# One score head of layer 1 moved: head 6 of the first half is asked for and ranked ahead of the second half's projections, head 7 inside the second attention

## The chip, the cores and the metric

The kernel runs on one core of a Trainium2 chip, in float32. The metric is device time in microseconds for one execution. TensorE (PE) multiplies, VectorE (DVE) ranks and accumulates, ScalarE (ACT) evicts PSUM and evaluates functions, GpSimd (POOL) looks up indices and issues gathers, SyncE (SP) issues the weight loads.

## The reference, cut to what matters

Two layers over 512 tokens of width 1024. Layer 0 mixes with a convolution, layer 1 with causal stick-breaking attention of 16 heads. Each is followed by a product-key expert layer (PEER):

```python
q = (hf @ w_q).reshape(T, PEER_HEADS, 2, PEER_DQH)          # 8 heads, two halves of 128
s = einsum('thcd,hcnd->thcn', q, sub_keys)                  # 128 scores each
top_s, top_i = lax.top_k(s, 16)                             # top 16 of each half
best_s, best_c = lax.top_k(all 256 sums, 16)                # top 16 of the sums
experts = i1 * 128 + i2 ; gates = softmax(best_s)           # 128 experts a token
y = sum_k gelu(u_tab[e_k] . x) * gate_k * v_tab[e_k]
```

Before each sub-layer the tokens are RMS-normed, scaled and shifted.

## The kernel before, in words

The tokens are taken in two halves of 256. In each half a "chunk" is a 1024 x 256 block of weights against the half: 16 matmuls of 128x256 into one of the two PSUM banks `acc`, from one of the two slots of `weights`. The list `CHAIN` (L84) fixes the order of all chunks; SP loads them by it, and `NUMBER` gives each chunk its bank, its slot and its semaphore counts, so every engine follows that one order. Each engine's program is written out by hand in its own function and waits on semaphores only.

For each of a half's 8 PEER heads the work goes round four engines. PE does the head's chunk (`by_channel("pk", ...)`, L719); ACT copies the query out (`take_q`, L1399); PE scores it against the keys (`score`, four matmuls, L858); ACT copies the scores out (`take_scores`, L1403); DVE ranks them (`rank`, L1753 to L1783), and marks places (`choose`, L1722; a head's places are marked inside the next head's `rank`, or in `mark_places`); POOL turns places into keys (`look_up`, L617 to L631). `select` issues the chunks and scores of a range of heads.

The stretch in question is layer 1, first half ranked while the second half is projected and attended:

1. PE: `select(1, 0, range(FIRST))` with `FIRST = 6`, so heads 0 to 5 of the first half; then the ten chunks `REST` of the second half's query, key and value projections (`project`, L719 and L711; ACT takes them at L1323).
2. `second_attention`: 8 pairs of heads. PE writes the logits of pair 0 (L973), then does one `pk` chunk, head `FIRST`, while ACT takes the sigmoids of pair 0 (L1368, which wait until POOL has looked up the heads so far, since they share SBUF room); then PE, ACT, POOL (`mask_past`, L643) and DVE (a scan L1688 and a product L1694) go round for each pair.
3. `attention_out`: PE scores head 6, then does four output chunks (L711); DVE adds each to the residual `x` (L1633, L1636) and ranks head 6 between the first ones.
4. The norm of the second half: ACT squares `x` (L1210) and takes the root (L1211), DVE the reciprocal (L1596), ACT scales 128 tokens at a time (L1214), PE transposes them (L748), ACT evicts them with scale and shift (L1275). PE does the chunk of head 7 of the first half (L719) ahead of the transposes and its score between the two; ACT copies query and scores in between, DVE ranks head 7.
5. `select(1, 1)`: the 8 heads of the second half; then `peer(1)`, two rounds over all experts: the first half densely by PE (L1075, L1084), the second half by gathers that DVE accumulates (L1815, L1833).

The first layer has a norm of the same form in front of its own first half's heads, with neither a chunk nor a score in it.

Of the kernel before, what the change touches and what calls it, by code (L numbers as in the profile page):

```python
# [61 lines left out]
for _name, _n in (("c", KB), ("g_mix", DEPTH * KB), ("g_ffn", DEPTH * KB), ("b_in", 2 * KB), ("w_dw", KB * WIDTH),  # L62
# [18 lines left out]
REST = [_i for _i in QKV if _i not in AMID]  # L81

FIRST = 6
CHAIN = ([("glu", 0, h, i) for h in range(2) for i in range(8)] +  # L84
         [(c, 0, h, i) for c, h, k in (("out", 0, range(4)), ("pk", 0, range(FIRST)), ("out", 1, range(4)),
                                       ("pk", 0, range(FIRST, 8)), ("pk", 1, range(8))) for i in k] +
         [(c, 1, h, i) for c, h, k in (("qkv", 0, BEGIN), ("out", 0, range(4)), ("qkv", 1, AMID), ("pk", 0, range(FIRST)),
                                       ("qkv", 1, REST), ("pk", 0, (FIRST,)), ("out", 1, range(4)),
                                       ("pk", 0, range(FIRST + 1, 8)), ("pk", 1, range(8))) for i in k])
NUMBER = {_c: _n for _n, _c in enumerate(CHAIN)}  # L90


# [68 lines left out]
def build(nc, a, out):  # L161
    with ExitStack() as ctx:
# [119 lines left out]
        turned = [acc[0], acc[1], mid[1]]  # L282
        UNITS = 2 * HEADS

        AFTER = FIRST

        PROJECTED = ((0, 1), (2,), (3, 4), (5,), (6, 7), (8,), (), ())

# [400 lines left out]
        def _(pe):  # L689
# [25 lines left out]
            def by_channel(stage, l, h, i):  # L715
                w, to = chunk_in(stage, l, h, i)
                for c in range(2):
                    for k in range(KB):
                        last = nc.tensor.matmul(to[:, c * HALF:(c + 1) * HALF], w[:, k * NC + c * P:k * NC + (c + 1) * P],  # L719
                                                columns_of[h][:, k, :], start=k == 0, stop=k == KB - 1)  # L720
                last.then_inc(acc_full, 1)
# [242 lines left out]
            def second_attention():  # L964
                pe.wait_ge(acc_free, free("qkv", 1, 1, QKV[-1]))

                def logits(pair):
                    if pair:
                        pe.wait_ge(sigs_ready, UNITS + 4 * pair)
                    for tt in range(2):  # L970
                        for e in range(2):
                            rows = slice(e * HD, (e + 1) * HD)
                            nc.tensor.matmul(out_e[2 * e + tt][:, 0:keys_seen(tt)], q_t[rows, pair, tt * P:(tt + 1) * P],  # L973
                                             keys_t[rows, pair, 0:keys_seen(tt)], start=True, stop=True,
                                             tile_position=(e * HD, 0)).then_inc(z_full, 1)

                def weights_t(pair):
                    for e in range(2):
                        for tt in range(2):
                            unit = 4 * pair + 2 * e + tt  # L980
                            pe.wait_ge(a_ready, UNITS + unit + 1)
                            if unit >= 3:
                                pe.wait_ge(a_t_ready, UNITS + unit - 2)
                            for j in range(keys_seen(tt) // P):
                                last = nc.tensor.transpose(turned[unit % 3][:, j * P:(j + 1) * P],
                                                           beta_of[pair % 2][:, e, tt, j * P:(j + 1) * P], ident[:, :])
                            last.then_inc(a_t_full, 1)

                def pair_out(pair):
                    pe.wait_ge(a_t_ready, UNITS + 4 * pair + 4)  # L990
                    if pair:
                        pe.wait_ge(o_ready, PAIRS + pair)
                    for j in range(TILES):
                        q0 = 0 if j < TILES - 1 else P
                        for e in range(2):
                            last = nc.tensor.matmul(mid[0][e * HD:(e + 1) * HD, q0:HALF],
                                                    values[:, j, pair * P + e * HD:pair * P + (e + 1) * HD],
                                                    a_t_of[pair % 2][:, e, j, q0:HALF], start=j == 0, stop=j == TILES - 1,
                                                    tile_position=(0, e * HD))
                    last.then_inc(o_full, 1)  # L1000

                logits(0)
                by_channel("pk", 1, 0, FIRST)
                for pair in range(PAIRS):
                    if pair + 1 < PAIRS:
                        logits(pair + 1)
                    if pair:
                        pair_out(pair - 1)
                    else:
                        pe.wait_ge(acc_free, free("pk", 1, 0, FIRST))  # L1010
                    weights_t(pair)
                pair_out(PAIRS - 1)

            def attention_out(h, between={}):
                if h:
                    pe.wait_ge(o_ready, (h + 1) * PAIRS - 1)
                    score(1, 0, FIRST, mid[1])
                pe.wait_ge(o_ready, (h + 1) * PAIRS)
                for i in range(4):
                    if i in between:  # L1020
                        between[i]()
                    by_token("out", 1, h, i, lambda k, tt: q_t[:, k, tt * P:(tt + 1) * P])
# [163 lines left out]
            normed_columns(1, 1, 0)  # L1186
            project(1, 0, 1)
            norm(1, 0, 1, lambda: project(1, 0, 2))
            select(1, 0, range(FIRST))
            score(1, 0, FIRST - 1)  # L1190
            for i in REST:
                project(1, i % 4, i // 4)
            second_attention()
            attention_out(1)
            by_channel("pk", 1, 0, PH - 1)
            norm(1, 1, 1, lambda: score(1, 0, PH - 1, out_e[0]))
            normed_columns(1, 1, 1)
            select(1, 1, between={2: lambda: back(1, 0), 4: lambda: back(1, 1)})
            peer(1)
# [2 lines left out]
        def _(act):  # L1202
# [158 lines left out]
            def second_attention():  # L1361
# [21 lines left out]
                    nc.scalar.activation(q_t[:, pair, :], mid[0][:, 0:HALF], ACT.Copy).then_inc(o_ready, 1)  # L1383


                act.wait_ge(looked_up, PK[1, 0] + FIRST)
                sigmoids(0)
                take_q(1, 0, FIRST)
                for pair in range(PAIRS):
                    if pair + 1 < PAIRS:  # L1390
                        sigmoids(pair + 1)
# [175 lines left out]
            spread_rows(1, range(2, 4), out_e[2:4])  # L1567
            squares(1, 0, 1)
            norm(1, 0, 1, lambda: (take(1, 0, 1), take(1, 0, 2)))
            select(1, 0, range(FIRST))  # L1570
            for i in REST:
                take(1, i % 4, i // 4)
            second_attention()
            take_scores(1, 0, FIRST, mid[1])
            squares(1, 1, 1)
            norm(1, 1, 1, None, (1, 0, PH - 1), (1, 0, PH - 1, out_e[0]))
            select(1, 1, between={2: lambda: take_back(1, 0), 3: lambda: exps(1, 0), 4: lambda: take_back(1, 1)})
            peer(1)

# [7 lines left out]
        def _(dve):  # L1587
# [453 lines left out]
            residual(1, 0, 2)  # L2041
            residual(1, 0, 3)
            reciprocal_root(1, 0, 1)
            for head in range(FIRST):
                rank(1, 0, head)

            mark_places(1, 0, FIRST - 1)
            attention(1)
            residual(1, 1, 0)
            rank(1, 0, FIRST, lambda: residual(1, 1, 1), True)  # L2050
            residual(1, 1, 2)
            residual(1, 1, 3)
            reciprocal_root(1, 1, 1)
            rank(1, 0, PH - 1)
            less_best(1, 0)
            for head in range(PH):
                rank(1, 1, head)
# [56 lines left out]
```

## Time and profile before

| | us |
|---|---|
| timed, median of 3 | 3086.51 |
| timed, lowest and highest | 3085.02, 3087.64 |
| profiled execution, its own time | 3081.3 |
| its span, first to last instruction | 3079.6 |
| PE busy | 2875.1 |
| DVE busy | 2277.6 |
| POOL busy | 1531.0 |

Starts in the rows further down are microseconds from the span's start. An arrow in brackets gives the idle time of the engine just before the row and what ended it.

### The profile page before, as it was taken

Reading aid. Unit: us, or ns where it says so; the run is one execution under the profiler, and the core shown is the slowest. Engines: PE = TensorE matmul, PEld = TensorE weight load, DVE = VectorE, ACT = ScalarE, POOL = GpSimd, SP = SyncE. Lnnn points to the kernel's source line nnn. Section 1 sums busy time; section 2 is a strip of 40 time slices with the busy share of each in tenths; the row PEclk is TensorE's granted clock in tenths of the full one; section 3 lists DMA queues with packets and bytes.
Section 4 is the critical chain, followed back from the end, with each engine's and each line's share of the span. In section 5 each row is a group of like instructions: output and inputs, shape, how many; then the busy total and the mean of one; then the engine's idle time right before and its main releaser. Section 6 shows DMA issues by size and latency. Waiting matters only on the chain.

```text
span 3079.6 us, 44116 instructions
## 1 busy us (share of the span) xinstructions
PE 2875.1 (93%) x12838; PEld 2079.9 (68%) x12838; DVE 2277.6 (74%) x4871; ACT 528.3 (17%) x1326; POOL 1531.0 (50%) x1695
## 2 busy tenths in 40 slices
PE   7998988999999999999788998789999999999997
PEld 5776768777666666666576867677766666655554
DVE  3999798888878755555583755998878788666666
ACT  2123216000000000000233153161000000000001
POOL 0001457555546644442351442585555556776774
PEclk9998989999999999999899999999999999999999
DMA  8553553999999999998784322338999999999998
GB/s 329 222 201 142 187 209 111 360 407 400 407 404 394 409 409 382 380 380 318 274 285 171 140 83 83 110 110 327 402 395 409 404 407 409 410 410 410 410 410 314
DMA packets 242645, 956.34 MB, mean 311 GB/s; under 512 B 26937, under 2 KB 27113, under 8 KB 224874
## 3 DMA queue, kind: packets, MB, share of 16 engines
q0 software_dynamic: 147456, 536.94, 45.0%
q1 hardware_dynamic: 95082, 418.12, 35.4%
q8 instruction: 49, 0.80, 0.1%
q14 instruction: 58, 0.48, 0.0%
HBM read 952.85 MB, written 2.10 MB: 310 GB/s over the span
## 4 chain that ended last, share of the span: by engine, by line
PE 61%; DMA 10%; issue 8%; DVE 7%; POOL 3%; ACT 2%; another core or an unknown queue 1%; POOLq 0%; DVEq 0%; ACTq 0%
PE acc L1075 21%; PE out_e L1084 20%; DMA v_rows<-in_pk_v,idx_now 8%; PE acc L719 8%; PE mid L1065 4%; PE acc L711 3%; POOL v_rows L551 2%; DVE mod_rows L1833 2%; PE mid L1056 1%; POOL u_rows L545 1%; DVE scratch L1865 1%; PE acc L1056 1%; DMA u_rows<-in_pk_u,idx_now 1%; PE mid L858 1%
## 5 line engine op out<-in xcount | busy, mean ns | idle before, releaser
L1084 PE MATMUL out_e<-weights,mod_rows 128*128 128x512 f32 x2048 | 930.0, 597 | 32.8 <-DVE mod_rows L1901 29.0
L1075 PE MATMUL acc<-h_t,weights 128*128 128x256 f32 x4096 | 930.5, 380 | 0.0
L1075 PEld LDWEIGHTS acc<-h_t,weights 128*128 128x128 f32 x4096 | 780.9, 191 | 218.2 <-issue 122.8
L551 POOL DMA_INDIRECT v_rows<-in_pk_v,idx_now x512 | 600.1, 1172 | 568.8 <-DVE mod_rows L1833 438.1
L1833 DVE SCALAR_TENSOR_TENSOR mod_rows<-v_rows,dots_acts,mod_rows 128x1024 f32<-128x1024 f32 x512 | 657.7, 1285 | 144.4 <-DMA v_rows<-in_pk_v,idx_now 127.5
L545 POOL DMA_INDIRECT u_rows<-in_pk_u,idx_now x512 | 548.1, 1071 | 303.5 <-issue 145.4
L1084 PEld LDWEIGHTS out_e<-weights,mod_rows 128*128 128x128 f32 x2048 | 381.4, 190 | 426.3 <-issue 372.4
L1815 DVE SCALAR_TENSOR_TENSOR u_rows<-u_rows,h_rows 128x1024 f32<-128x1024 f32 x512 | 621.6, 1223 | 41.6 <-DMA u_rows<-in_pk_u,idx_now 37.7
L1901 DVE TENSOR_TENSOR mod_rows<-mod_rows,region 128x256 f32<-128x256 f32 x256 | 110.3, 431 | 376.2 <-ACT mod_rows L1482 303.8
L1482 ACT ACTIVATE mod_rows<-acc 128x256 f32<-128x256 f32 x256 | 97.4, 384 | 1306.2 <-PE acc L1075 754.3
L617 POOL CAST top_f<-top_i 128x64 f32<-128x64 uint32 x32 | 7.7, 240 | 528.3 <-DVEq L1773 523.3
L719 PE MATMUL acc<-h_t,weights 128*128 128x256 f32 x1024 | 235.9, 391 | 12.7 <-ACT h_t L1275 8.4
L719 PE MATMUL acc<-u_rows,weights 128*128 128x256 f32 x1024 | 228.3, 382 | 3.5 <-ACT u_rows L1275 2.6
L719 PEld LDWEIGHTS acc<-h_t,weights 128*128 128x128 f32 x1024 | 199.1, 196 | 46.9 <-ACT h_t L1275 9.2
L719 PEld LDWEIGHTS acc<-u_rows,weights 128*128 128x128 f32 x1024 | 194.8, 192 | 31.1 <-ACT u_rows L1275 2.8
L1654 DVE SCALAR_TENSOR_TENSOR region<-region,cols 128x256 f32<-128x256 f32 x480 | 191.1, 480 | 0.1
L1065 PEld LDWEIGHTS mid<-scratch 128*128 128x128 f32 x1024 | 124.0, 192 | 7.0 <-issue 3.9
L1065 PE MATMUL mid<-scratch 128*128 128x64 f32 x1024 | 121.7, 272 | 2.0 <-DVE scratch L1854 2.0
L711 PE MATMUL acc<-weights,region 128*128 128x256 f32 x512 | 114.9, 384 | 3.4 <-DVE x L1636 2.9
L711 PEld LDWEIGHTS acc<-weights,region 128*128 128x128 f32 x512 | 97.4, 192 | 23.2 <-issue 9.3
L540 POOL CAST idx_now<-pick_idx 128x8 int32 (+1 forms) x128 | 72.2, 564 | 46.1 <-DVE u_rows L1815 29.8
L1056 PE MATMUL mid<-scratch 128*128 128x128 f32 x512 | 66.8, 285 | 19.6 <-DVE scratch L1869 19.5
(259 smaller groups left out, 2343.8 us busy)
## 6 DMA issues: line engine op xcount, KB each, us to landing
weights<-in_u_t SPq DMA_DIRECT2D x256, 512.0 KB
weights<-in_pk_v SPq DMA_DIRECT2D x256, 512.0 KB
weights<-in_pk SPq DMA_DIRECT2D x32, 1024.0 KB
v_rows<-in_ada SPq DMA_DIRECT2D x30, 1024.0 KB, 7.3
weights<-in_w_qkv SPq DMA_DIRECT2D x24, 1024.0 KB
weights<-in_w_in SPq DMA_DIRECT2D x16, 1024.0 KB
weights<-in_ada SPq DMA_DIRECT2D x8, 1024.0 KB, 4.9
weights<-in_w_out SPq DMA_DIRECT2D x8, 1024.0 KB
```

What stands on the lines that cost most here:

```text
L545: nc.gpsimd.indirect_dma_start(u_rows[:, r, :], None, a["pk_u"], bass.IndirectOffsetOnAxis(ap=idx_now[:, 0, par, r:r + 1], axis=0)).then_i ...
L551: nc.gpsimd.indirect_dma_start(v_rows[:, r % VR, :], None, a["pk_v"], bass.IndirectOffsetOnAxis(ap=idx_now[:, 1, par, r:r + 1], axis=0)).t ...
L711: last = nc.tensor.matmul(to[:, tt * NC:(tt + 1) * NC], lhs(k, tt), w[:, k * NC:(k + 1) * NC], start=k == 0 and bias is None, stop=k == KB ...
L719: last = nc.tensor.matmul(to[:, c * HALF:(c + 1) * HALF], w[:, k * NC + c * P:k * NC + (c + 1) * P], columns_of[h][:, k, :], start=k == 0, ...
L1056: last = nc.tensor.matmul(first_banks[n % 2][t // 4][:, t % 4 * NK:(t % 4 + 1) * NK], twos[:, t, :], ones[:, first:first + 2, :].rearrange ...
L1065: last = nc.tensor.matmul(mid[s][:, t * ROUND:(t + 1) * ROUND], hot2[:, s, t, :], hot1[:, s, t, :], start=True, stop=True)
L1075: last = nc.tensor.matmul(acc[s][:, 0:HALF], weights[:, s, k * P:(k + 1) * P], h_t[:, k, :], start=k == 0, stop=k == KB - 1)
L1084: last = nc.tensor.matmul(out_e[2 * tt + c][:, :], e_act[:, s, tt * P:(tt + 1) * P], weights[:, s, D + c * 512:D + (c + 1) * 512], start=F ...
L1654: steps.behind(stt_op(out=to, in0=seen, scalar=tap, in1=to, op0=ALU.mult, op1=ALU.add))
L1815: stt_op(out=u_rows[:, r, :], in0=u_rows[:, r, :], scalar=1.0, in1=h_rows[:, q % 2, :], op0=ALU.mult, op1=ALU.mult, accum_out=dots[:, bass ...
L1833: stt_op(out=y, in0=v_rows[:, r % VR, :], scalar=acts[:, bass.ds(b * BATCH + r, 1)], in1=y, op0=ALU.mult, op1=ALU.add).then_inc(v_used, 1)
L1901: tt_op(e_now, e_now, gate, ALU.mult).then_inc(e_act_ready, 1)
```

## The change

`FIRST` stays 6 for layer 0. In layer 1 the new `LAST_HEAD = 7` takes its place: head 6 is asked for, scored and ranked with heads 0 to 5, ahead of the ten `REST` chunks; head 7 takes the place that head 6 had in the attention and the output; the norm of the second half holds no chunk and no score. The number of instructions of each kind is the same.

```diff
+LAST_HEAD = PH - 1
...
-         [(c, 1, h, i) for c, h, k in (("qkv", 0, BEGIN), ("out", 0, range(4)), ("qkv", 1, AMID), ("pk", 0, range(FIRST)),
-                                       ("qkv", 1, REST), ("pk", 0, (FIRST,)), ("out", 1, range(4)),
-                                       ("pk", 0, range(FIRST + 1, 8)), ("pk", 1, range(8))) for i in k])
+         [(c, 1, h, i) for c, h, k in (("qkv", 0, BEGIN), ("out", 0, range(4)), ("qkv", 1, AMID), ("pk", 0, range(LAST_HEAD)),
+                                       ("qkv", 1, REST), ("pk", 0, (LAST_HEAD,)), ("out", 1, range(4)), ("pk", 1, range(8))) for i in k])
...
-        AFTER = FIRST
+        AFTER = LAST_HEAD
...
-                by_channel("pk", 1, 0, FIRST)
+                by_channel("pk", 1, 0, LAST_HEAD)
...
-                        pe.wait_ge(acc_free, free("pk", 1, 0, FIRST))
+                        pe.wait_ge(acc_free, free("pk", 1, 0, LAST_HEAD))
...
-                    score(1, 0, FIRST, mid[1])
+                    score(1, 0, LAST_HEAD, mid[1])
...
-            select(1, 0, range(FIRST))
-            score(1, 0, FIRST - 1)
+            select(1, 0, range(LAST_HEAD))
+            score(1, 0, LAST_HEAD - 1)
...
             attention_out(1)
-            by_channel("pk", 1, 0, PH - 1)
-            norm(1, 1, 1, lambda: score(1, 0, PH - 1, out_e[0]))
+            norm(1, 1, 1)
...
-                act.wait_ge(looked_up, PK[1, 0] + FIRST)
+                act.wait_ge(looked_up, PK[1, 0] + LAST_HEAD)
...
-                take_q(1, 0, FIRST)
+                take_q(1, 0, LAST_HEAD)
...
-            select(1, 0, range(FIRST))
+            select(1, 0, range(LAST_HEAD))
...
-            take_scores(1, 0, FIRST, mid[1])
+            take_scores(1, 0, LAST_HEAD, mid[1])
             squares(1, 1, 1)
-            norm(1, 1, 1, None, (1, 0, PH - 1), (1, 0, PH - 1, out_e[0]))
+            norm(1, 1, 1)
...
-            for head in range(FIRST):
+            for head in range(LAST_HEAD):
                 rank(1, 0, head)
 
-            mark_places(1, 0, FIRST - 1)
+            mark_places(1, 0, LAST_HEAD - 1)
             attention(1)
-            residual(1, 1, 0)
-            rank(1, 0, FIRST, lambda: residual(1, 1, 1), True)
-            residual(1, 1, 2)
-            residual(1, 1, 3)
+            for i in range(4):
+                residual(1, 1, i)
             reciprocal_root(1, 1, 1)
-            rank(1, 0, PH - 1)
+            rank(1, 0, LAST_HEAD, None, True)
             less_best(1, 0)
```

PE, from the chunk of head 4 of the first half to the first two `REST` chunks, of before (`mid<-u_rows,scratch` is a score, `acc<-h_t,weights` a chunk of the first half, `acc<-u_rows,weights` one of the second):

```order
L858 MATMUL mid1<-u_rows,scratch 128x128 x4
L719 MATMUL acc1<-h_t,weights 128x256 x16
L858 MATMUL mid0<-u_rows,scratch 128x128 x4
L858 MATMUL mid1<-u_rows,scratch 128x128 x4
L719 MATMUL acc0<-u_rows,weights 128x256 x16
L719 MATMUL acc1<-u_rows,weights 128x256 x16
```

The same place of the change (all lines of the code stand one further down):

```order
L859 MATMUL mid1<-u_rows,scratch 128x128 x4
L720 MATMUL acc1<-h_t,weights 128x256 x16
L859 MATMUL mid0<-u_rows,scratch 128x128 x4
L720 MATMUL acc0<-h_t,weights 128x256 x16
L859 MATMUL mid1<-u_rows,scratch 128x128 x4
L859 MATMUL mid0<-u_rows,scratch 128x128 x4
L720 MATMUL acc1<-u_rows,weights 128x256 x16
```

One chunk of 16 matmuls and one score of 4 have come in ahead of the second half's projections.

PE from the last output chunk of the attention to the second half's first head, of before (`mid<-ident,h_rows` are the transposes of the norm):

```order
L711 MATMUL acc0<-weights,region 128x256 x16
L719 MATMUL acc1<-h_t,weights 128x256 x16
L748 MATMUL mid0<-ident,h_rows 128x128 x4
L748 MATMUL mid1<-ident,h_rows 128x128 x4
L858 MATMUL out_e0<-u_rows,scratch 128x128 x4
L748 MATMUL mid0<-ident,h_rows 128x128 x4
L748 MATMUL mid1<-ident,h_rows 128x128 x4
L719 MATMUL acc0<-u_rows,weights 128x256 x16
```

The same place of the change:

```order
L712 MATMUL acc1<-weights,region 128x256 x16
L749 MATMUL mid0<-ident,h_rows 128x128 x4
L749 MATMUL mid1<-ident,h_rows 128x128 x4
L749 MATMUL mid0<-ident,h_rows 128x128 x4
L749 MATMUL mid1<-ident,h_rows 128x128 x4
L720 MATMUL acc0<-u_rows,weights 128x256 x16
```

The chunk and the score have gone from here; only the transposes stand between the output and the second half's first chunk.

ACT inside that norm, as the difference from before to the change (L1399 copies a query, L1403 scores):

```order
 L1211 ACTIVATE root<-sumsq,eps_col 128x2
 L1214 ACTIVATE h_rows<-x,rstd 128x1024
-L1399 ACTIVATE scratch<-acc1 128x512
 L1275 ACTIVATE u_rows<-mid0,mod_cols 128x128 x4
 L1275 ACTIVATE u_rows<-mid1,mod_cols 128x128 x4
-L1403 ACTIVATE u_rows<-out_e0 128x2x256
 L1214 ACTIVATE h_rows<-x,rstd 128x1024
```

Two copies have gone from between the two scalings.

## Rows read from the trace of the kernel before

**Rows 1.** The page: span, and instructions of the whole program.

```profile
span 3079.6 us, 44116 instructions
```

**Rows 2.** The chain that ended last, 1720 to 1930: start, length, what.

```profile
1721.39 0.89 PE mid L858 x8
1722.28 6.91 PE acc L719 x32
1729.19 1.85 PE mid L858 x16
...
1793.19 6.92 PE acc L711 x32
...
1800.79 1.77 PE out_e L973 x8
```

**Rows 3.** The same chain, 1700 to 2300, behind the attention.

```profile
1864.78 27.64 PE acc L711 x128
...
1893.96 1.16 ACT scratch L1210 x2
```

**Rows 4.** POOL's instructions in order of time, 1660 to 1830.

```profile
1804.16 0.54 POOL L643 TENSOR_SCALAR_AFFINE_SELECT region<-region 128x128 f32<-128x128 f32 x2 [38.68 <-ACT region L1368]
```

**Rows 5.** DVE's instructions in order of time, 1755 to 1960.

```profile
1805.64 2.12 DVE L1688 TENSOR_TENSOR_SCAN region<-region 128x384 f32<-128x384 f32 x2 [46.18 <-POOL region L643]
...
1903.70 0.49 DVE L1753 MAX8 top<-u_rows 128x8 f32<-128x128 f32 x2 [5.53 <-ACT u_rows L1403]
...
1920.69 0.49 DVE L1753 MAX8 top<-v_rows 128x8 f32<-128x128 f32 x2 [3.44 <-ACT v_rows L1403]
...
1929.43 0.49 DVE L1753 MAX8 top<-v_rows 128x8 f32<-128x128 f32 x2 [0.79 <-ACT v_rows L1403]
...
1944.76 0.69 DVE L1722 TENSOR_TENSOR u_rows<-place_i,dots_acts 128x1024 bf16<-128x1024 uint16 x1
1954.12 0.69 DVE L1722 TENSOR_TENSOR u_rows<-place_i,dots_acts 128x1024 bf16<-128x1024 uint16 x1
```

**Rows 6.** PE's instructions in order of time, the norm before the second half.

```profile
1892.25 7.07 PE L719 MATMUL acc<-h_t,weights 128*128 128x256 f32 x32
1899.46 1.09 PE L748 MATMUL mid<-ident,h_rows 128*128 128x128 f32 x8
...
1908.34 9.73 PE L719 MATMUL acc<-u_rows,weights 128*128 128x256 f32 x32 [2.61 <-ACT u_rows L1275]
```

**Rows 7.** ACT's instructions in order of time, the same norm.

```profile
1898.26 1.15 ACT L1214 ACTIVATE h_rows<-x,rstd 128x1024 f32<-128x1024 f32 x1 [0.36 <-DVE rstd L1596]
...
1902.91 0.64 ACT L1403 ACTIVATE u_rows<-out_e 128x512 f32<-128x512 f32 x1
1903.39 1.20 ACT L1214 ACTIVATE h_rows<-x,rstd 128x1024 f32<-128x1024 f32 x1
```

**Rows 8.** Stretches of 1 us: busy by engine, granted clock, DMA share, GB/s.

```profile
1907.00:1908.00 1.00, 0.00 (x0) 0.00 (x0) 1.00 (x7) 1.00 (x4) 0.47 (x2) 0.50 0.00 0
...
1914.00:1915.00 1.00, 1.00 (x6) 0.87 (x5) 0.80 (x6) 0.00 (x0) 0.00 (x0) 1.00 0.00 0
```

**Rows 9.** Layer 0's norm of the same form: ACT, ACT, PE in order of time.

```profile
238.98 1.15 ACT L1214 ACTIVATE scratch<-x,rstd 128x1024 f32<-128x1024 f32 x1 [0.46 <-DVE rstd L1596]
...
244.09 1.19 ACT L1214 ACTIVATE scratch<-x,rstd 128x1024 f32<-128x1024 f32 x1
...
249.44 9.75 PE L719 MATMUL acc<-h_t,weights 128*128 128x256 f32 x32 [2.14 <-ACT h_t L1275]
```

**Rows 10.** DVE: first and last step of the dense round, layers 0 and 1.

```profile
534.49 0.91 DVE L1883 MEMSET mod_rows<- 128x1024 f32 x1 [0.39 <-DVE u_rows L1815]
...
1033.84 0.69 DVE L1838 TENSOR_TENSOR scratch<-mod_rows,g_row 128x512 f32<-128x512 f32 x1
...
2078.37 0.91 DVE L1883 MEMSET mod_rows<- 128x1024 f32 x1 [0.39 <-DVE u_rows L1815]
...
2579.70 0.69 DVE L1838 TENSOR_TENSOR scratch<-mod_rows,g_row 128x512 f32<-128x512 f32 x1
```

## The prediction

> **What bounds the kernel now.** I began with the page for the span [rows 1], then followed the chain that ended last through layer 1's middle, because the change lives there and nowhere else. The reader should see in it three stretches with different limits.
>
> Ahead of the second attention the chain is PE alone: chunk after chunk of 6.91 us without a gap, from the first half's queries through the ten projections, the last of them starting at 1793.19, and then the logits at 1800.79 [rows 2]. So before the attention whatever is added to PE's queue is added to the time. DVE and POOL say the same from the other side: DVE stands idle for 46.18 us before its first scan [rows 5], POOL for 38.68 us before its first mask [rows 4].
>
> Behind the attention PE does the four output chunks back to back, 27.64 us [rows 3], and then the norm starts: at 1893.96 ACT squares, and this is a chain of latencies that no engine fills. It ends when PE starts the second half's first chunk at 1908.34 [rows 6]. Of these 14.4 us PE uses some: it does head 7's chunk from 1892.25 for 7.07 us, then transposes and a score [rows 6]. That work lies in time in which PE would wait anyway.
>
> From head 1 of the second half on the ranks on DVE bound it. Head 0's rank starts at 1920.69 after 3.44 us of waiting for scores, head 1's at 1929.43 after 0.79 us, and from there a head takes DVE 9.36 us (from one L1722 at 1944.76 to the next at 1954.12) with no wait for scores any more [rows 5]. What starts this train is PE's first chunk of the second half, and everything behind it, the dense and gathered rounds included, hangs on the last rank. A delay ahead of it therefore passes to the end one for one.
>
> **The change part by part.** (1) Added ahead of the projections: one chunk and one score on PE. The chunk of the neighbouring head takes 6.91 us in the chain and a score 0.89 us [rows 2]. PE has no gap there for them, so logits, attention, output and norm all move later by 6.91 + 0.89 = +7.80 us. The ACT copies of query and scores ride along beside PE.
>
> (2) Head 6's rank, about 9.4 us, moves on DVE to ahead of the attention, with its look-up on POOL. ACT's first sigmoid waits for that look-up. The cover is the idle time of both engines there: POOL's 38.68 us [rows 4], DVE's 46.18 us [rows 5], which grow by 7.80 us through (1) and shrink by one head's 9.4. Cost 0; without the cover a head's rank and look-up would hold up the attention.
>
> (3) Inside the attention head 7 stands for head 6, the same 16 matmuls: 0. The bank is the other of the two, but the wait ahead of the transposes is for the same chunk.
>
> (4) Head 6's rank is gone from between the residuals. Those residuals follow PE's output chunks, which run without a gap [rows 3], so nothing becomes earlier: 0.
>
> (5) Removed in the norm: head 7's chunk and score on PE, which lay in PE's waiting time, and on ACT two copies. The copy of the scores does stand on the chain, 0.64 us at 1902.91, just ahead of the second scaling at 1903.39 [rows 7]. Against that PE now has nothing to do from the last output chunk to the transposes. In the kernel before, the granted clock was 0.50 at 1907, after PE had waited, and back at 1.00 by 1914 [rows 8], so PE was at the 1.2 GHz level at the start of the chunk at 1908.34, which took 9.73 instead of 7.07 us [rows 6]. Once PE waits earlier, the transposes too will run at the lower level. I do not have to guess this sum: layer 0's norm before its first half is exactly the new form, no chunk and no score inside. There the way from the first scaling (238.98) to the first chunk (249.44) is 10.46 us and the chunk takes 9.75 us [rows 9]; here it is 1898.26 to 1908.34, 10.08 us [rows 6, 7], and 9.73 us. So: +0.38 us for the way, +0.02 us for the chunk, together +0.4 us.
>
> (6) Head 7's rank on DVE starts right behind the reciprocal instead of waiting 5.53 us for its scores, and is done earlier. The next thing on DVE is head 0 of the second half, which waits for its scores already before [rows 5]. Gain 0.
>
> Sum: 7.80 + 0.4 = **+8.2 us**. The profiled execution took 3081.3 us of its own (span 3079.6 us [rows 1] and 1.7 around it) and would become 3089.5; it lies 5.2 us under the timed median. On the median of the runs: 3086.5 + 8.2 = **3094.7 us**, 0.27% slower. About 0.2%, 6.2 us here, is what a measurement of this kernel can tell from no change, so the effect is just over it.
>
> **A rule against the trace.** In the trace the clock fell while PE waited in the norm and was half for the chunk's first 5 us [rows 8]. The page "TensorE: Matmul & The Clock Gate" of the Trainium skill says, under "What's actually happening", that the throttled state is the default and that activity releases it, and that the moment of the change depends on where the first matmul falls. By that rule the change, which takes the activity out of the norm, pays a little more, and the price of the first chunk may differ from one program to the next. By the rows the two cases differ by 0.02 us only, and the sum goes by them.
>
> The bounds of the clock's part: the first chunk wholly at 2.4 GHz would take 7.07 us, which is 2.7 us less than before [rows 6]; wholly at 1.2 GHz it would take twice a chunk, 14.1 us, 4.4 us more than 9.73. So the sum lies between 8.2 - 2.7 = +5.5 and 8.2 + 4.4 = +12.6 us. I take the value in the middle because two norms of this trace agree on it.
>
> **The rivals.** *A. The first chunk escapes the low clock.* For it: only that clock changes fall where they will. Against: PE waits longer than before, not shorter. Sum +5.5 us, 3092.0, within 0.2%. Chance 0.07.
>
> *B. It stays low for the whole chunk.* For: the longer wait. Against: layer 0's waited even longer and took 9.75 us [rows 9]. +12.6 us, 3099.1. Chance 0.06.
>
> *C. The dense rounds come to lie differently.* The same first round took 499.35 us in layer 0 (534.49 to 1033.84) and 501.33 us in layer 1 [rows 10], so 2.0 us a round are open, and there are two: 8.2 -+ 4.0 gives 3090.7 or 3098.7. Against: nothing in the rounds changes, and the delay moves all engines alike. Chance 0.05 for the low side, which would read as no change, 0.03 for the high.
>
> *D. The faster side: DVE is what bounds, from the attention to the last rank.* Then taking a head off DVE behind the attention and hiding it before would give its 9.4 us back, and if the chunk in front of the attention hid as well, the time would be 3086.5 - 9.4 = 3077.1. The point from which it decides is DVE's wait between the residuals and head 1: it must be zero. The rows have 5.53 + 3.44 + 0.79 us of waiting there [rows 5], and PE ahead of the attention has no gap. Even at DVE's bound the 7.80 us of PE would leave only -1.6. Chance 0.03.
>
> *E. The change does not do what it says: head 6's look-up ends too late and the attention waits for it.* It needs the 38.68 us of POOL's idle time used up by one head of 9.4 us; only a rank held up by its scores could do that. If one whole head of 9.4 us were then late, the sum would be 8.2 + 9.4 = 17.6 us, 3104.1. Chance 0.02.
>
> **How the numbers follow.** The forecast itself has 0.74, with its own range of 3093 to 3096.5. Slower by over 0.2% (above 3092.7): forecast 0.74 less 0.02 for its low edge, B 0.06, C high 0.03, E 0.02: 0.83. Within 0.2%: A 0.07, C low 0.05, edge 0.02: 0.14. Faster: D 0.03. The range must leave out at most 2 in 10: I take it from 3091.5, just under A, to 3098.5, near C's high side, which leaves out C low, B, D and E, 0.16.
>
> **What would show it.** In the profile of the changed kernel: seven chunks of the first half's queries and then the projections with no gap on PE, the attention's first logits near 1808.6; POOL's idle time before its first mask about 37 us (38.68 + 7.8 - 9.4); the output chunks at 1872.6; ACT's first scaling near 1906.1, PE's first chunk of the second half near 1916.5 and 9.7 us long; head 0's rank with a wait of some 10 us for scores instead of 3.44; head 1's rank near 1937.6, and the dense round's memset near 2086.6. The prediction is wrong in its first step if the logits move by less than 7.8 us, in its fifth if the way from the scaling to the chunk is not about 10.5 us, and in its frame if the delay at the memset is not found again at the end.

## The result, and the profile after

| | before | changed |
|---|---|---|
| median of 20 runs, us | 3088.12 | 3093.78 |
| lowest and highest, us | 3083.3, 3096.03 | 3088.23, 3102.19 |
| ratio, 95% interval | | 1.0017 (1.0009 to 1.0025) |
| span of the profiled execution, us | 3079.6 | 3094.6 |

The changed kernel is slower by 0.17%, about 5.3 us (2.8 to 7.7 by the interval). The two profiled executions lie 15.0 us apart. That is not the change alone, and the first thing to do is to see where the 15.0 us arise.

PE's instructions of the changed kernel in order of time, from the first half's first query chunk to the attention's first logits (in the changed kernel the lines of PE's and POOL's programs shown here stand one further down, those of ACT and DVE where they stood):

```profile
1688.71 8.86 PE L720 MATMUL acc<-h_t,weights 128*128 128x256 f32 x32 [2.60 <-ACT h_t L1275]
1698.26 1.16 PE L859 MATMUL mid<-u_rows,scratch 128*128 128x128 f32 x8 [0.69 <-ACT scratch L1399]
...
1737.36 7.07 PE L720 MATMUL acc<-h_t,weights 128*128 128x256 f32 x32
1744.27 2.01 PE L859 MATMUL mid<-u_rows,scratch 128*128 128x128 f32 x16
...
1816.04 1.77 PE L974 MATMUL out_e<-region 64*128 64x384 f32 x8 [0.69 <-ACT region L1323]
```

The same stretch of before, where it is not among the rows already shown:

```profile
1682.95 7.17 PE L719 MATMUL acc<-h_t,weights 128*128 128x256 f32 x32 [2.61 <-ACT h_t L1275]
1690.81 1.16 PE L858 MATMUL mid<-u_rows,scratch 128*128 128x128 f32 x8 [0.69 <-ACT scratch L1399]
```

Three things can be read off. PE comes to the first query chunk 5.76 us later (1688.71 against 1682.95), though not one instruction ahead of it differs. Most of this arises in layer 0's expert rounds: the two profiles are 0.4 us apart at DVE's start of them (L1863, at 460.77 and 461.14) and 6.0 us apart at its first norm behind them (L1600, at 1478.20 and 1484.22). That chunk itself takes 8.86 instead of 7.17 us, 1.69 more, at a mean granted clock of 0.62 in the 4 us from 1688, against 1.00 in the 4 us from 1682 of before. And from the first score to the logits (1800.79 in [rows 2]) it is 117.78 us against 109.98: **+7.80 us**, the chunk and the score that were added, to the hundredth.

DVE's first scan and POOL's first mask in the changed kernel, each with the idle time before it, and then DVE around the norm and in the dense round:

```profile
1820.88 2.12 DVE L1688 TENSOR_TENSOR_SCAN region<-region 128x384 f32<-128x384 f32 x2 [44.70 <-POOL region L644]
...
1935.26 0.49 DVE L1753 MAX8 top<-v_rows 128x8 f32<-128x128 f32 x2 [10.86 <-ACT v_rows L1403]
...
1944.00 0.49 DVE L1753 MAX8 top<-v_rows 128x8 f32<-128x128 f32 x2 [0.79 <-ACT v_rows L1403]
...
2093.71 0.91 DVE L1883 MEMSET mod_rows<- 128x1024 f32 x1 [0.39 <-DVE u_rows L1815]
...
2593.73 0.69 DVE L1838 TENSOR_TENSOR scratch<-mod_rows,g_row 128x512 f32<-128x512 f32 x1
```

```profile
1819.41 0.54 POOL L644 TENSOR_SCALAR_AFFINE_SELECT region<-region 128x128 f32<-128x128 f32 x2 [37.22 <-ACT region L1368]
```

Head 6's rank and look-up fit into the idle time: of 46.18 and 38.68 us [rows 4, 5] DVE still has 44.70, POOL 37.22 us. Behind the attention DVE gained nothing from having one head less: its wait for the scores of the second half's head 0 grew from 3.44 to 10.86 us, and head 1 waits the same 0.79 us.

The norm of the second half in the changed kernel, ACT's scalings and PE:

```profile
1912.65 1.15 ACT L1214 ACTIVATE h_rows<-x,rstd 128x1024 f32<-128x1024 f32 x1 [0.36 <-DVE rstd L1596]
...
1917.76 1.18 ACT L1214 ACTIVATE h_rows<-x,rstd 128x1024 f32<-128x1024 f32 x1
```

```profile
1913.86 1.97 PE L749 MATMUL mid<-ident,h_rows 128*128 128x128 f32 x8 [7.04 <-ACT h_rows L1214]
...
1923.15 9.49 PE L720 MATMUL acc<-u_rows,weights 128*128 128x256 f32 x32 [2.18 <-ACT u_rows L1275]
```

From the first scaling to the first chunk it is 10.50 us against 10.08 [rows 6, 7], and the transposes take 1.97 us instead of 1.09: PE is at the 1.2 GHz level already there (granted clock 0.50 at 1913). The two profiles then differ stage by stage like this (the stages are the differences of the starts shown in the rows):

| stage | difference, us |
|---|---|
| up to the first query chunk (nothing changed) | +5.76 |
| first query chunk, to its score (nothing changed) | +1.69 |
| first score to the logits | +7.80 |
| logits to the first scaling | -0.86 |
| first scaling to the first chunk | +0.42 |
| that chunk to the dense memset | +0.53 |
| first dense round | -1.31 |
| the rest (the remainder to 15.0 us of span) | +0.97 |

Only in two of these, +7.80 and +0.42, did the forecast put a cost of the change. The change also touches the attention and the ranks (-0.86 and +0.53), where it forecast 0. What differs there and in the stages that nothing changed had to be compared with the scatter between executions.

### The profile page after: what moved, and what is told of

It is laid out like the page before. It is cut to its first block, busy times and chain, and to the rows that moved or that the text cites. A ratio compares the mean times of both kernels' runs of the same rounds, so it can differ in the third digit from the quotient of the medians.

```text
span 3094.6 us, 44115 instructions
## 1 busy us (share of the span) xinstructions
PE 2879.5 (93%) x12838; PEld 2083.0 (67%) x12838; DVE 2275.8 (74%) x4871; ACT 527.9 (17%) x1326; POOL 1527.5 (49%) x1695
## 4 chain that ended last, share of the span: by engine, by line
PE 61%; DMA 10%; issue 8%; DVE 7%; POOL 3%; ACT 1%; another core or an unknown queue 1%; POOLq 0%; DVEq 0%; SPq 0%; ACTq 0%
PE acc L1076 21%; PE out_e L1085 20%; DMA v_rows<-in_pk_v,idx_now 9%; PE acc L720 8%; PE mid L1066 4%; PE acc L712 3%; DVE mod_rows L1833 1%; POOL v_rows L552 1%; PE mid L1057 1%; DVE scratch L1865 1%; PE acc L1057 1%; PE mid L859 1%; DMA u_rows<-in_pk_u,idx_now 1%; POOL u_rows L546 1%
```

## The experiments

Each ratio is to the kernel before, run beside it on the same chip. In the diffs "before" or "changed" says which kernel was edited.

**1. The kernel before, again.** No edit.

> The kernel before, unchanged, for the floor of the measurement. All theories: ratio 1.000. The way from the first scaling of the second half's norm to its first chunk is 10.1 us; from the start of PE's first chunk of the first half's queries to the attention's first logits 117.8 us if that first chunk runs at the higher clock throughout, up to 7 us more if not. If the moments of the clock scatter from one execution to the next, the stages before layer 1 differ by several us between this profile and that of before, although the program is the same; if they are fixed by the program, they agree within 0.3 us.

Measured: 0.9997 (0.9987 to 1.0006), 3086.53 against 3087.69 us. The profiled execution had a span of 3093.9 us, 14.3 us more than the other profile of the same program. PE and ACT in it, first query chunk and norm:

```profile
1687.20 8.86 PE L719 MATMUL acc<-h_t,weights 128*128 128x256 f32 x32 [2.60 <-ACT h_t L1275]
...
1905.48 1.09 PE L748 MATMUL mid<-ident,h_rows 128*128 128x128 f32 x8
...
1910.65 1.97 PE L748 MATMUL mid<-ident,h_rows 128*128 128x128 f32 x8 [3.18 <-ACT h_rows L1214]
1914.80 9.60 PE L719 MATMUL acc<-u_rows,weights 128*128 128x256 f32 x32 [2.18 <-ACT u_rows L1275]
```

```profile
1904.28 1.15 ACT L1214 ACTIVATE h_rows<-x,rstd 128x1024 f32<-128x1024 f32 x1 [0.36 <-DVE rstd L1596]
```

The unchanged program also has the chunk of 8.86 us, also reaches it 4.25 us later than in the first profile, and, what matters for step 5, also has its second transposes at the lower level (1.97 us): from scaling to chunk 10.52 us, not 10.08. So the moments of the clock scatter between executions, and the 0.4 us of the norm are inside that scatter. The profiles of the other runs say the same: where the norm is as in before, the way from scaling to chunk is 10.08, 10.52, 10.54 (run 9), 10.06 (run 3) and 10.08 us (run 8); where it is as in the change, it is 10.50, 10.49 (run 2), 10.50 (run 6) and 10.49 us (run 10). The change makes the longer of two cases the rule, which is worth 0 to 0.4 us.

**2. The changed kernel, again.** No edit.

> The changed kernel again. Path theory (added chunk and score 7.80 us, norm 0.4 us, nothing given back): 8.2 us slower, ratio 1.0027; chunk start to logits 7.8 us more than before, scaling to first chunk 10.5 us. Rival (part of it is given back behind the attention): ratio 1.0018 or less, and the stretch from the logits to the last rank or the dense rounds is 2 to 3 us shorter than before in this profile as well.

Measured: 1.0021 (1.0012 to 1.0029), 3094.04 against 3087.69 us. The rows that bound its stretch ahead of the attention:

```profile
1698.60 1.16 PE L859 MATMUL mid<-u_rows,scratch 128*128 128x128 f32 x8 [0.69 <-ACT scratch L1399]
...
1816.38 1.77 PE L974 MATMUL out_e<-region 64*128 64x384 f32 x8 [0.69 <-ACT region L1323]
```

117.78 us once more. The interval takes in both 1.0018 and 1.0027, so the times alone do not decide between the theories, but the part that the rival wants given back is not in the stages: the norm and the ranks take as long as in the first profile of the change.

**3. An unread chunk ahead of the attention** (before).

```diff
             score(1, 0, FIRST - 1)
+            for c in range(2):
+                for k in range(KB):
+                    nc.tensor.matmul(out_e[0][:, c * HALF:(c + 1) * HALF], ident[:, :], columns_of[0][:, k, :], start=k == 0,
+                                     stop=k == KB - 1)
             for i in REST:
```

> The kernel before with a 17th to 32nd matmul more: a chunk whose product nobody reads, into a free bank, between head 5's score and the ten projections. Everything else stands where it stood before. Path theory: the chunk before the attention costs its own length whatever it computes, 6.9 us, ratio 1.0022, and the way from the first score of the first half to the logits is 116.9 instead of 110.0 us. Rival (the change's price comes from what else moved: head 6's rank and look-up, the banks, the emptied norm): well under 3 us, ratio below 1.001.

Measured: 1.0016 (1.0007 to 1.0025), 3094.93 against 3089.73 us, with the expected 1.0022 inside the interval. The interval also reaches just below the rival's 1.001, so it is the stage that decides. PE:

```profile
1697.81 1.16 PE L858 MATMUL mid<-u_rows,scratch 128*128 128x128 f32 x8 [0.69 <-ACT scratch L1403]
...
1737.87 7.07 PE L1193 MATMUL out_e<-h_t,ident 128*128 128x256 f32 x32
...
1814.69 1.77 PE L973 MATMUL out_e<-region 64*128 64x384 f32 x8 [0.69 <-ACT region L1327]
```

116.88 us, as expected: 6.90 more than before. Sixteen matmuls that compute nothing of use, with every rank and wait where it was, make 6.90 of the 7.80 us of this stretch, and in the times nearly the price of the change (1.0016 beside 1.0017 and 1.0021). This is the experiment that singles out its cause: PE's full stretch ahead of the attention.

**4. Head 7's chunk taken out of the norm** (before): 2 of its 16 matmuls are left, so that this head's queries are incomplete.

```diff
+                blocks = 1 if (stage, l, h, i) == ("pk", 1, 0, 7) else KB
                 for c in range(2):
-                    for k in range(KB):
+                    for k in range(blocks):
...
-                                                columns_of[h][:, k, :], start=k == 0, stop=k == KB - 1)
+                                                columns_of[h][:, k, :], start=k == 0, stop=k == blocks - 1)
```

> The kernel before with head 7's chunk in the norm cut from 16 matmuls to 2. Theory of step 5 (that chunk lies in PE's waiting time, and its loss only cools PE): time within 1 us of before, ratio 1.000; the transposes run at the lower clock level, the way from first scaling to first chunk grows from 10.1 by about 0.4 to 0.9 us. Rival (the chunk does cost time in the norm, so that removing it was a gain of the change): the way from the last residual to the second half's first chunk is over 0.5 us shorter and the time is below before.

Measured: 1.0006 (0.9998 to 1.0015), 3088.53 us. PE and ACT in the norm:

```profile
1906.11 1.97 PE L749 MATMUL mid<-ident,h_rows 128*128 128x128 f32 x8 [6.19 <-ACT h_rows L1215]
...
1911.73 1.97 PE L749 MATMUL mid<-ident,h_rows 128*128 128x128 f32 x8 [1.95 <-ACT h_rows L1215]
1915.89 2.47 PE L720 MATMUL acc<-u_rows,weights 128*128 128x256 f32 x5 [2.18 <-ACT u_rows L1276]
```

```profile
1904.91 1.15 ACT L1215 ACTIVATE h_rows<-x,rstd 128x1024 f32<-128x1024 f32 x1 [0.36 <-DVE rstd L1597]
```

10.98 us from scaling to chunk. The chunk did lie in waiting time: taking it away gave nothing back (the interval begins at 0.9998), and this way became 0.9 us longer than in the first profile of before, 0.5 than in the second.

**5. An unread chunk in the norm** (changed). The same four lines as in 3, ahead of `norm(1, 1, 1)`.

> The changed kernel with such an unread chunk in the norm, where head 7's chunk was before. Theory (PE waits there anyway, the work only keeps its clock up): the end of the last output chunk to the second half's first chunk within 0.5 us of the changed kernel's, transposes at the higher clock level, time as the changed kernel's, 1.0020 to 1.0027 to before. Rival (the clock in the norm carries part of the price): 2 us or more come back, ratio below 1.0015.

Measured: 1.0023 (1.0013 to 1.0033), 3096.29 against 3089.73 us. The ratio lies above the rival's 1.0015, though its interval reaches below it. PE and ACT:

```profile
1900.90 7.07 PE L1198 MATMUL out_e<-h_t,ident 128*128 128x256 f32 x32
1908.11 1.09 PE L749 MATMUL mid<-ident,h_rows 128*128 128x128 f32 x8
1912.79 1.50 PE L749 MATMUL mid<-ident,h_rows 128*128 128x128 f32 x8 [3.59 <-ACT h_rows L1218]
1916.48 3.75 PE L720 MATMUL acc<-u_rows,weights 128*128 128x256 f32 x8 [2.19 <-ACT u_rows L1279]
```

```profile
1906.91 1.15 ACT L1218 ACTIVATE h_rows<-x,rstd 128x1024 f32<-128x1024 f32 x1 [0.36 <-DVE rstd L1600]
```

The work fits in and speeds the transposes up (1.09 and 1.50 us), 9.57 us from scaling to chunk: the norm of the change with PE kept busy is 0.9 us shorter, more than the 0.5 us that I had allowed. The times show nothing of it. That the norm and the ranks carry no price of the change is seen better in all profiles together: from the first square to the dense round's memset it is 184.3 to 185.3 us in five profiles with the norm as in before (both of before, runs 3, 8 and 9), and 184.0 to 185.5 us in four with the norm as in the change (both of the change, runs 6 and 10).

**6. Head 6's chunk cut to 2 of 16 matmuls** (changed), so that head's queries are incomplete. The same edit as in 4, with head 6.

> The changed kernel with head 6's chunk of the first half cut from 16 matmuls to 2 (so that head's queries are incomplete). Path theory: 28 of the chunk's 32 passes are gone, 28/32 x 6.91 = 6.05 us less than the changed kernel, which leaves 8.2 - 6.05 = +2.2 us to before, ratio 1.0007; the stretch from PE's first chunk to the logits is 6.05 us shorter than in the changed kernel. Rival (something other than PE sets the start of the attention, or it is given back later): the logits come earlier by less than 4 us, or the end does not follow them.

Measured: 1.0015 (1.0005 to 1.0025), 3092.43 us: +4.7 us, where 2.2 were expected. PE came to the logits 4.48 us earlier than in the changed kernel (113.30 us from first score), not 6.05:

```profile
1733.73 2.01 PE L860 MATMUL mid<-u_rows,scratch 128*128 128x128 f32 x16
1737.04 20.99 PE L721 MATMUL acc<-u_rows,weights 128*128 128x256 f32 x96 [1.30 <-DMA weights<-in_w_qkv]
```

The cut chunk is so short that the next block of weights is not there: PE waits 1.30 us for a transfer that a whole chunk hides. That is most of the 1.57 us by which the stretch missed its forecast. The run was a poor ablation; run 3, which adds instead of cutting, has no such side effect.

**7. The opposite of the change** (before): five heads ahead, head 5 in the attention, heads 6 and 7 in the norm.

```diff
+HELD = 5
...
-            select(1, 0, range(FIRST))
-            score(1, 0, FIRST - 1)
+            select(1, 0, range(HELD))
+            score(1, 0, HELD - 1)
...
-            by_channel("pk", 1, 0, PH - 1)
-            norm(1, 1, 1, lambda: score(1, 0, PH - 1, out_e[0]))
+            by_channel("pk", 1, 0, PH - 2)
+            norm(1, 1, 1, lambda: (score(1, 0, PH - 2, out_e[0]), by_channel("pk", 1, 0, PH - 1)))
+            score(1, 0, PH - 1, out_e[1])
...
+            rank(1, 0, PH - 2)
             rank(1, 0, PH - 1)
```

`CHAIN`, ACT's copies and the waits follow in the same way.

> The opposite of the change, from the kernel before: heads 0 to 4 ahead of the projections, head 5 in the attention, heads 6 and 7 in the norm (head 7's chunk between the two transposes), ranked there. Path theory: one chunk and score less before the attention, -7.8 us; head 7's chunk of 6.9 us fills a wait of 3 us between the transposes, so the second half's first chunk comes about 4 us later behind the scaling; DVE now has one more rank in the norm, so that rank 7 ends some 7 us later and head 1 of the second half starts its rank 3 us later against the scaling than before. Sum -7.8 + 3 to 4 = -4 to -5 us, ratio 0.9985. Rival (DVE is what bounds behind the attention, so that a rank more costs its 9.4 us): +1.6 us, ratio 1.0005 or more.

Measured: 0.9993 (0.9985 to 1.0002), 3088.35 against 3089.73 us: about 2 us, less than the 4 to 5 expected, and not told from nothing. PE and DVE:

```profile
1696.17 1.16 PE L860 MATMUL mid<-u_rows,scratch 128*128 128x128 f32 x8 [0.69 <-ACT scratch L1404]
...
1798.34 1.77 PE L975 MATMUL out_e<-region 64*128 64x384 f32 x8 [0.69 <-ACT region L1328]
...
1901.23 7.07 PE L721 MATMUL acc<-h_t,weights 128*128 128x256 f32 x32
...
1911.84 7.14 PE L721 MATMUL acc<-u_rows,weights 128*128 128x256 f32 x32 [1.69 <-ACT u_rows L1280]
```

```profile
1928.08 0.47 DVE L1759 MAX8 top<-v_rows 128x8 f32<-128x128 f32 x2
...
1935.96 0.51 DVE L1759 MAX8 top<-v_rows 128x8 f32<-128x128 f32 x2
```

The stretch ahead of the attention is 102.17 us, 7.8 less, as the path theory says. But the ranks of the second half's heads 0 and 1 start with no wait for scores: DVE is now what bounds from the norm on. Head 1's starts 37.75 us after the first scaling (1898.21) against 31.17 before, 6.6 us later, where I had 3. By the profile -7.8 and +6.6 leave -1.2 us. Of the rival there is this much truth: behind the attention PE and DVE are close, taking a rank away gives nothing and adding one costs 6.6 of its 9.4 us.

**8. A projection spread over the attention** (before). If any PE work ahead of the attention is paid in full, take some away that needs no rank. The values of the last four heads are not used before the attention's last pairs.

```diff
-                                       ("qkv", 1, REST), ("pk", 0, (FIRST,)), ("out", 1, range(4)),
+                                       ("qkv", 1, REST[:-1]), ("pk", 0, (FIRST,)), ("qkv", 1, REST[-1:]), ("out", 1, range(4)),
...
-        turned = [acc[0], acc[1], mid[1]]
+        turned = [acc[NUMBER["pk", 1, 0, FIRST] % 2], mid[1]]
+        SPLIT = [2, 2, 2, 2, 2, 3, 3, 0]
...
+                def piece(pair):
+                    for n in range(sum(SPLIT[:pair]), sum(SPLIT[:pair + 1])):
+                        tt, k = n // KB, n % KB
+                        last = nc.tensor.matmul(to[:, tt * NC:(tt + 1) * NC], columns_of[1][:, k, tt * P:(tt + 1) * P],
+                                                w[:, k * NC:(k + 1) * NC], start=k == 0, stop=k == KB - 1)
...
                 for pair in range(PAIRS):
                     if pair + 1 < PAIRS:
                         logits(pair + 1)
+                    if pair == 0:
+                        w, to = chunk_in("qkv", 1, 1, REST[-1])
+                    piece(pair)
...
+                    if pair == PAIRS - 2:
+                        take(1, 3, 2)
...
-            for i in REST:
+            for i in REST[:-1]:
                 project(1, i % 4, i // 4)
```

> From the kernel before: the last of the ten projections (values of head pairs 6 and 7) is taken out of PE's full stretch ahead of the attention and done inside it, 2 or 3 matmuls after each pair's logits, in the bank that the transposes give up (two banks instead of three). Path theory: the logits come 6.9 us earlier (score of head 0 to logits 103.1 us); in the attention PE gets 6.9 us more beside DVE's scans, 0.9 to 1.3 us a pair, of which 0 to 3 us show: sum -4 to -7 us, ratio 0.9978 to 0.9987. Rival (PE bounds the attention too, or two banks are too few): the attention is 6 us or more longer and the ratio is 1.000.

Measured: **0.9978 (0.9969 to 0.9988)**, 3077.55 against 3084.26 us, a ratio below that of both kernels, and clear of the scatter. PE:

```profile
1691.48 1.16 PE L860 MATMUL mid<-u_rows,scratch 128*128 128x128 f32 x8 [0.69 <-ACT scratch L1418]
...
1794.55 1.77 PE L975 MATMUL out_e<-region 64*128 64x384 f32 x8 [0.69 <-ACT region L1340]
...
1803.36 1.77 PE L975 MATMUL out_e<-region 64*128 64x384 f32 x8
1805.07 1.13 PE L1011 MATMUL acc<-weights,u_rows 128*128 128x256 f32 x4
```

103.07 us ahead of the attention, 6.9 less; and the attention, with 6.9 us more on PE, takes 93.94 us from the first logits to ACT's first square (at 1888.49), where before took 93.17 and the ten profiles without the moved chunk 92.3 to 95.6, 94.0 in the mean. Beside DVE's scans PE had that room.

**9. Control: two banks for the transposes** (before).

```diff
-        turned = [acc[0], acc[1], mid[1]]
+        turned = [acc[NUMBER["pk", 1, 0, FIRST] % 2], mid[1]]
...
-                            if unit >= 3:
-                                pe.wait_ge(a_t_ready, UNITS + unit - 2)
+                            if unit >= 2:
+                                pe.wait_ge(a_t_ready, UNITS + unit - 1)
```

> Control for the run beside it: the kernel before with two banks instead of three for the attention's transposes, nothing else. Path theory: a unit comes from DVE every 1.6 us and ACT empties a bank in 0.6 us, so nothing waits for it: ratio 1.000, attention 93.5 to 97 us. Rival: each unit waits for its bank, 0.3 us or more a unit, 10 us in all, ratio 1.003.

Measured: 1.0002 (0.9993 to 1.0011), 3084.50 against 3084.26 us. The attention takes 95.43 us in its profile, inside the expected 93.5 to 97 and inside what profiles with three banks show (92.3 to 95.6). The third bank was worth nothing that the times can tell; the gain of 8 is the moved chunk's.

**10. The change with the same projection spread** (changed): the edits of 8 with `LAST_HEAD` for `FIRST`.

> The changed kernel with the value chunk of the run value_spread inside its attention in the same way. Path theory (what stands ahead of the attention on PE is paid in full, whichever chunk it is, and the prices add): 7.8 for the change, -6.9 for the value chunk, about +0.7 in the attention, so +1.6 us to the kernel before, ratio 1.0005; the way from head 0's score to the logits is 110.9 us. Rival (the two places depend on each other): outside of 0 to 4 us.

Measured: 1.0001 (0.9988 to 1.0014). PE:

```profile
1693.70 1.16 PE L861 MATMUL mid<-u_rows,scratch 128*128 128x128 f32 x8 [0.69 <-ACT scratch L1418]
...
1804.57 1.77 PE L976 MATMUL out_e<-region 64*128 64x384 f32 x8 [0.69 <-ACT region L1340]
```

110.87 us: the price of the change and the gain of the projection add on PE's stretch to 0.01 us. The medians, 3087.33 against 3084.58 us, lie further apart than the ratio says, inside its interval. Beside run 8 (0.9978) the ratio puts the price of the change at 0.23%, about 7 us: a third measurement of it, though a wide one.

## Why the prediction came out as it did, point by point

**Step 1, the chunk and score ahead of the attention, +7.80 us:** right, and shown. All profiles of the change have 117.77 or 117.78 us there, all of before 109.97 or 109.98, and run 3 has the chunk's part alone. Runs 7, 8 and 10 moved this stretch by whole chunks the other way or both ways. The forecast named starts as well, the logits near 1808.6, and they came at 1816.04; all of that miss is the 7.45 us of the two stages ahead, which nothing had changed. The start of an instruction was no test of the step, its distance from PE's first score was.

**Step 2, the rank and look-up are covered:** right; POOL's 37.22 us were forecast as about 37.

**Steps 3, 4 and 6, nothing gained in the attention, at the residuals and in head 7's rank:** right; the wait of head 0's rank became 10.86 us, forecast some 10. What run 7 adds is how near DVE is: a rank more there is paid for the most part.

**Step 5, the norm, +0.4 us:** in the profile pair it was there, +0.42 us against +0.38 forecast, and the chunk's 9.49 us against 9.73. But as a difference between the kernels the term was mis-sized: with the norm of before two profiles of five have the same 10.5 us. A single execution had given me the better of two cases for before and I took it for the rule; the term should have been 0 to 0.4. The Trainium skill says ("TensorE: Matmul & The Clock Gate", "What's actually happening") that the moment of the change of clock depends on where the first matmul falls. The trace agrees: the norm's second transposes took 1.09 us in one execution of before and 1.97 in the other.

**The sum, 8.2 us:** the two measurements give 1.0017 and 1.0021, 5.3 and 6.5 us, with 2.8 to 7.7 and 3.7 to 9.0 as their intervals. The step shown by the profiles, 7.8 us, lies just above the first interval's edge and inside the second; 8.2 lies a little further out. Whether the last 1 to 2 us are given back somewhere or are the chance of these runs stays open. I did not find them in a stage: against the repeated profile of before the change's stages from the logits to the memset are between 1 us shorter and 1 us longer, and before's own rounds, from the memset to the end, differ by 8 us between its two profiles (1001.2 and 1009.5 us).

That the predicted 3094.7 us lies only 0.9 us above the measured median is partly luck. Two misses cancel: the 20 runs of before have a median 1.6 us above the three that I had, and the medians differ by 5.7 us where I forecast 8.2.

**The chances:** I gave 0.83 to slower by over 0.2%. The ratios 1.0017 and 1.0021 lie on either side of that bound, so this was too sure: with 8.2 us against a bound of 6.2, a scatter of the runs of some us, which the three runs shown did not let me see, leaves a good deal more than 0.14 to no change. The direction was safe, the size relative to the bound was not.

**The rivals:** A (the first chunk at the higher clock) and B (all of it at the lower) did not occur in any profile of the two kernels; the chunk took 9.49 to 9.73 us there. A's short chunk did occur in run 7, 7.14 us, where PE works until shortly before it instead of waiting. C was right that the rounds scatter and too small about the size: it allowed 4.0 us, and two profiles of before differ by 8. D is refuted for the kernel before by the growth of DVE's wait (3.44 to 10.86 us) and by run 3, and turns true from the norm on when a rank is added (run 7). E did not occur: POOL kept 37.22 us of idle time.

## What to carry to other kernels

Moving work from one place of a queue to another is worth the difference between the two places, so look at both: here the old place was a wait that the chunk filled for nothing, the new one a stretch without a gap, and by the profiles the chunk was paid in full although the total work stayed the same. When a stretch of one engine is full and the next is bound by another, look in the full one for work that is needed late, and spread it in small pieces over the next: that gave 0.22% here where the change lost about as much. And take a term of some tenths of a us from several profiles of the same program, not from one.

## What the runs showed of the hardware that I had not expected

The attention took different times in profiles of programs that are the same in it: from the first logits to the first square 92.3 us in the first profile of the change and 95.6 us in run 3. The mean granted clock of the whole stretch does not order these times (0.98 in the change and 0.95 in run 3, but 0.98 also in run 5, which takes 93.9 us). In these profiles what orders them is where in the stretch the clock falls. The first 58 us, in which DVE's scans set the pace, and the 9 us behind them, in which DVE is nearly done and PE has the rest of the attention to do, in the change:

```profile
1816.04:1874.04 58.00, 49.14 (x313) 30.73 (x313) 51.66 (x63) 46.87 (x102) 47.49 (x64) 0.97 0.11 37
1874.04:1883.04 9.00, 8.05 (x52) 6.34 (x51) 0.92 (x2) 2.87 (x6) 0.00 (x0) 1.00 0.00 0
```

and in run 3:

```profile
1814.69:1872.69 58.00, 49.17 (x313) 30.55 (x313) 51.22 (x62) 47.51 (x103) 46.33 (x64) 0.97 0.11 37
1872.69:1881.69 9.00, 7.45 (x35) 5.27 (x36) 1.36 (x3) 2.05 (x4) 0.00 (x0) 0.62 0.01 2
```

Each row names the stretch, its length, the busy time of PE, PEld (PE's loading of weights), DVE, ACT and POOL with their instructions, the mean granted clock, the DMA share and the GB/s. The first part is alike. In the second the clock is 1.00 in the one and 0.62 in the other, PE gets through 52 matmuls in the one and 35 in the other, and the attention ends 3.2 us later. A run between the two is 5, with 1.00 in the first part, 0.81 in the second and 93.9 us. A fall in the first part costs less: before has 0.94 there and 0.99 in the second and takes 93.2 us, run 4 has 1.00 in both and takes 92.3 us. PE has short waits in the attention, and in some executions its clock falls there and in others not, for the same instructions. With PE filled up (runs 8 and 10) the mean was 1.00 in both; without, in one profile of ten (run 4).

So an execution of the same work scatters by 3.3 us in the attention and by 1.69 us in the first query chunk. The largest part, though, lies ahead of both: the first query chunk started anywhere from 1681.94 (run 8) to 1689.05 us (run 2), with the same program in front of it. Against these, a price of 7.8 us shows in single profiles only when it is taken from one stage.
